# Pooling as products with banded matrices, a native fp32 output product, half of the first modulation tiles on TensorE, and another order of ScalarE's work, in the head of a four-chain fp32 kernel

## The diff under test

Four things. (1) Of the four first modulation tiles the second and the fourth are no longer summed on VectorE but are native products of TensorE with silu(c) as a stationary of one column (`ada_row`); ScalarE copies the row out, and TensorE turns it. The first activations are modulated and split in two halves (channel blocks 0 to 3 of both token tiles, then 4 to 7), and `z_qk` waits for each half where it reads it. (2) ScalarE splits `z_n` tiles 1 and 2 ahead of the Silu of the convolution. (3) In the even mixer the pooled quarter is produced in natural layout, and mean minus value is a product with banded matrices that come from HBM (`e_mean`, 12 native products of 128x128 by 128x128); the mixer's other operands are read by VectorE straight from the banks. (4) `e_out` is a native fp32 product without splits, with the pooled rows of its weight first; `e_b`, the gate, comes last before it. The four bank copies of `x_v0` go from VectorE to ScalarE, and the keys of both layers share one buffer.

```diff
 def make_plan():
     p.add("bias_rows")
+    p.add("ada_r1", taker="scalar")
     p.add("T0", 4)
+    p.add("ada_r3", taker="scalar")
     p.add("ada", taker="scalar")
...
-    p.add("x_v0", 4)
+    p.add("x_v0", 4, "scalar")
     p.add("T4", 4)
-    p.add("e_z", 8)
+    p.add("e_pv", 2)
+    p.add("e_u", 2)
+    p.add("e_mean", 2)
+    p.add("e_c", 2)
     p.add("e_pool", 2)
+    p.add("e_b", 2)
     p.add("e_out", 4)
...
-    return not (stage.startswith("ada") or "." in stage or stage in ("x_k1", "x_v1") or stage == "merge" and i % 8 == 7)
+    return not (stage.startswith("ada") or "." in stage or stage in ("e_out", "x_k1", "x_v1") or stage == "merge" and i % 8 == 7)
...
-            po.wait_ge(S_("ada_summed"), 3 * PARTS)
+            po.wait_ge(S_("ada_summed"), 2 * PARTS)
...
-            po.dma_start(e_inv.rearrange("p a b -> p (a b)"), io["pool_inv"]).then_inc(S_("inv_in"), 16)
+            po.dma_start(e_mat.rearrange("p a b -> p (a b)"), io["pool_mat"]).then_inc(S_("mat_in"), 16)
...
 # TensorE
-            norm_T(0)
+            def ada_row(i):
+
+                bank = claim(f"ada_r{i}")
+                for part in range(PARTS):
+                    w = raw(tile_no[f"ada_r{i}"], part)
+                    for j in range(2):
+                        k = 2 * part + j
+                        mm = pe.matmul(bank[0:1, :], stat(620 + k, 1), w[:, j, :], start=k == 0, stop=k == KD - 1)
+                    mm.then_inc(pe_filled if part == PARTS - 1 else S_("part_used"), 1)
+
+            pe.wait_ge(S_("silu_c"), 1)
+            ada_row(1)
+            ... (the 16 transposes of T0, by halves)
+            ada_row(3)
...
-            pe.wait_ge(S_("h0T_split"), 4)
-            transposed("z_qk", 2)
+            for n in range(2):
+                product(tile_no["z_qk"] + n, [two_blocks("z_qk", 2 * n + j, 2 * P * j) for j in range(2)], None,
+                        ready=None if n else "h0T_split")
...
-            transposed("e_z", 4)
-            pe.wait_ge(S_("pooled_ready"), 1)
+            natural("e_pv", 1)
+            transposed("e_u", 1)
+            pe.wait_ge(S_("mat_in"), 16)
+            after(pe, "e_pv", 1)
+            for i in range(2):
+                bank = claim("e_mean", i)
+                for b in range(2):
+                    g = 2 * i + b
+                    x = [e_pvn[:, t, g * P:(g + 1) * P] for t in range(NT)]
+                    pe.matmul(bank[:, b * S:b * S + P], x[0], e_mat[:, 3 * g, :], start=True, stop=True)
+                    pe.matmul(bank[:, b * S + P:(b + 1) * S], x[0], e_mat[:, 3 * g + 2, :], start=True, stop=False)
+                    mm = pe.matmul(bank[:, b * S + P:(b + 1) * S], x[1], e_mat[:, 3 * g + 1, :], start=False, stop=True)
+                mm.then_inc(pe_filled, 1)
+            transposed("e_c", 1)
+            after(pe, "e_mean", 1)
             ... (the 4 products with pool_w, as before)
+            transposed("e_b", 1)
             after(pe, "e_pool", 1)
-            pe.wait_ge(S_("e_split"), 2)
-            natural("e_out", 2)
+            for n in range(2):
+                fills = [("e_out", 2 * n + t, [(slice(0, BLK), slice(0, BLK), cols_at(t * P, P), False)]) for t in range(NT)]
+                for part in range(PARTS):
+                    if n == 0 and part == 2:
+                        after(pe, "e_b", 1)
+                    product(tile_no["e_out"] + n, fills, e_yT, part)
 # ScalarE
             high("z_n")
+            high("z_n", i=1)
+            high("z_n", i=2)
 
             act.wait_ge(S_("conv_ready"), 1)
             step(act.activation(qkT, qkT, ACT.Silu), "qk_ready")
-            high("z_n", i=1)
-            high("z_n", i=2)
...
-            high("e_z", 0, 3)
+            high("e_pv", 0, 3)
             high_T("T4")
-            high("e_z", 3)
-            for i in range(1, 4):
-                high("e_z", i=i)
-            high("e_out", 0, 2)
-
-            act.wait_ge(pe_filled, plan.mark("e_z", 7))
-            for b in range(2):
-                act.wait_ge(S_("e_yT_ready"), b + 1)
-                high_S(e_yT[:, 4 * b:4 * b + 4, :], 4 * b)
-            high("e_out", 2)
-            high("e_out", i=1)
+            for i in range(4):
+                n, t = i // 2, i % 2
+                take(x_vs[0][:, t, n * BLK:(n + 1) * BLK], "x_v0", i)
+            high("e_pv", 3)
+            for stage in ("e_u", "e_c", "e_b"):
+                high(stage)
 # VectorE
-            for i in range(1, 4):
-                sum_ada(i)
+            sum_ada(1)
...
+            modulated(0)
+            modulated(1)
+            split_h0(0)
+            split_h0(1)
+            modulated(2)
+            modulated(3)
+            split_h0(2)
+            split_h0(3)
...
-            take_mem_values(0)
             split_T("T4")
-            (the pooling: 10 shifted sums, 10 edge copies, 4 scalings, 4 subtractions, over four groups)
+            for t in range(NT):
+                step.free(v.tensor_copy(e_pvn[:, t, :], filled(v, "e_pv", t)), "e_pv", t)
+            take_blocks("e_u", 2, e_u)
+            take_blocks("e_mean", 2, e_pool)
...
+                step.free(v.tensor_tensor(e_cu[:, b, 2:], filled(v, "e_c", i).rearrange("p (b t) -> p b t", b=2), e_u[:, b, :],
+                                          ALU.mult), "e_c", i)
             (the convolution, 12 instructions, as before)
-            split_S(e_yT[:, 0:4, :], 0, "e_split")
             (the scaled copies of e_pool, as before)
-            split_S(e_yT[:, 4:8, :], 4, "e_split")
+            for i in range(2):
+                b = slice(2 * i, 2 * i + 2)
+                step.free(v.tensor_tensor(e_yT[:, 4 + 2 * i:6 + 2 * i, :], filled(v, "e_b", i).rearrange("p (b t) -> p b t", b=2),
+                                          e_y[:, b, :], ALU.mult), "e_b", i)
             add_to_x("e_out")
```

More of the change, by code:

```diff
@@ L254, in tiles_in_order @@
 def tiles_in_order():
-    t = [("ada", i) for i in range(4)]
+    t = [("ada", 0), ("ada_r1", 0), ("ada", 1), ("ada_r3", 0)]
     t += [("z_qk", 1), ("z_qk", 3)] + [("z_n", 2 * i + 1) for i in range(5)]
@@ L262, in tiles_in_order @@
     t += [("down", i) for i in range(6)] + [("x_k0", 1), ("x_k0", 3), ("x_v0", 1), ("x_v0", 3)]
-    t += [("e_z", 2 * i + 1) for i in range(4)] + [("e_out", 1), ("e_out", 3)]
+    t += [("e_pv", 1), ("e_u", 1), ("e_c", 1), ("e_b", 1), ("e_out", 1), ("e_out", 3)]
     for c, (l, _) in enumerate(CHAINS):
@@ L372, in build @@
         memT = area(0, KD, S)
-        e_z = area(2048, 16, S)
+        e_pvn = area(2048, NT, 512)
+        e_u = area(3072, 4, S)
+        e_y = area(4096, 4, S)
         e_cu = area(6144, 4, S + 2)
-        e_pv = area(7176, 4, S + 16)
-        e_t = area(8264, 2, S + 16)
         e_pool = area(8808, 4, S)
-        e_inv = area(9832, 4, S)
-        e_yT = area(10856, 8, S)
+        e_mat = area(9832, 12, P)
+        e_yT = area(11368, 8, S)
         HT = area(2048, KD, P)
@@ L444, in build @@
         c_rep = gain[:, 0, :].rearrange("p (k n) -> p k n", k=KD)
-        x_kT1 = sb("x_kT1", [P, 8, S])
-        x_kTs, x_vs = [area(12928, 8, S), x_kT1], [area(14976, NT, D), area(0, NT, D)]
+        x_kT1 = sb("x_kT", [P, 8, S])
+        x_kTs, x_vs = [x_kT1, x_kT1], [area(14976, NT, D), area(0, NT, D)]
         mem_in = area(15368, NT, D)
@@ L506, in build @@
             if stage == "ada":
-                used.append([("ada_summed", PARTS * n + part + 1) for part in range(PARTS)])
+                used.append([("ada_summed", PARTS * i + part + 1) for part in range(PARTS)])
                 continue
@@ L703, in _ @@
             load_gain(6)
-            low("e_z")
-            low("e_out")
+            low("e_pv")
+            low("e_u")
+            low("e_c")
+            low("e_b")
             for c, (l, t) in enumerate(CHAINS):
@@ L730, in raw, with product @@
                 return wait_landed(pe, n, part).rearrange("p (k n) -> p k n", k=2)
-            def product(n, fills, act, one=None):
+            def product(n, fills, act, one=None, ready=None):
                 if one in (None, 0):
@@ L742, in product @@
                 for part in range(PARTS) if one is None else [one]:
+                    if ready:
+                        pe.wait_ge(S_(ready), part // 2 * 2 + 2)
                     if act is None:
@@ L922, in _ @@
             pe.wait_ge(S_("const_in"), 16)
-            norm_T(0)
+            def ada_row(i):
[9 more added lines that the diff above has]
+            for i in range(4):
+                g, t = i // 2, i % 2
+                pe.wait_ge(S_("h_ready"), t + 1)
+                bank = claim("T0", i)
+                for j in range(4):
+                    mm = pe.transpose(bank[:, j * P:(j + 1) * P], H[:, t, (4 * g + j) * P:(4 * g + j + 1) * P], ident)
+                mm.then_inc(pe_filled, 1)
+            ada_row(3)
             bank = claim("ada")
             for i in range(4):
-                pe.wait_ge(S_("ada_summed"), PARTS * (i + 1))
+                if i % 2:
```

(70 more changed lines are left out.)

## What the kernel has to compute

```python
c_act = silu(c)                                  # (1, 1024)
mod = c_act @ ada_w + ada_b                      # (1, 6144)
sh1, sc1, g1, sh2, sc2, g2 = split(mod, 6)
h = rms_norm(x, norm1_g) * (1 + sc1) + sh1
z = h @ w_in + b_in                              # q, k first (conv, silu), then v, o, attention q, k, v

def short_conv_pool_mixer(h, w_in, conv_w, pool_w, pool_scale, w_out):
    u, gate_c, gate_b, pv = split(h @ w_in, (512, 512, 512, 512))
    z = causal_depthwise_conv3(gate_c * u, conv_w)
    y_a = gate_b * z
    for gi, w in enumerate((2, 4, 8, 16)):       # groups of 128 columns
        mean = (cs[:, 1:, sl] - cs[:, lo, sl]) / cnt      # causal mean over the last w tokens
        groups.append(mean - pv[..., sl])
    y_b = einsum('bsgc,gcd->bsgd', pooled, pool_w) * pool_scale
    return concatenate([y_a, y_b], -1) @ w_out
```

## Baseline

| what | value |
|---|---|
| time, median of 3 runs | 2464.88 us (2464.68 to 2465.12) |
| the profiled execution: its own time / its span | 2470.63 us / 2468.5 us |
| busy PE, DVE, ACT, POOL | 85%, 58%, 32%, 39% of the span |
| granted TensorE clock, mean | 0.955 |
| chain that ended last, by engine | PE 51%, DVE 26%, DMA 15%, ACT 4% |
| W_lo on POOL (L667), one of 512 KB | 2450 ns mean, x160 |
| W_hi on ACT (L1280), one of 512 KB | 1058 ns mean, x160 |
| native fp32 product, 128x128 by 128x512 (L846, three groups) | 603 to 627 ns mean |
| one of the split products, 128x128 by 128x256 (L758) | 289 ns mean; a busy PE stretch of 10 us holds 85 of them at full clock |

### Its profile

The page is one execution under the profiler, slowest core; times in us unless marked ns, Lnnn a source line. Parts: engine busy times, 40 slices in busy tenths (PEclk is TensorE's granted clock), DMA queues, the critical chain, the costliest instruction groups (busy, mean ns, idle before and its releaser), DMA issues.

```text
span 2468.5 us, 26155 instructions
## 1 busy us (share of the span) xinstructions
PE 2107.3 (85%) x8926; PEld 1356.1 (55%) x8926; DVE 1442.3 (58%) x3722; ACT 794.1 (32%) x1833; POOL 970.3 (39%) x693
## 2 busy tenths in 40 slices
PE   3899979998967789998789999988999998777776
PEld 3764759987856656653235655454565545433322
DVE  6354242126741876735576975568597656867755
ACT  1332234344311232323334243323334332333332
POOL 2630547788720223233433233322323332244442
PEclk9899989999979899999999999998999999899999
DMA  8446545556525899999999999999999999699997
GB/s 331 136 155 204 168 151 162 167 174 192 171 74 176 330 357 420 375 385 424 425 369 421 392 423 420 421 378 360 421 394 396 420 421 418 256 425 410 412 425 305
DMA packets 144374, 793.93 MB, mean 322 GB/s; under 512 B 16024, under 2 KB 18200, under 8 KB 77680
## 3 DMA queue, kind: packets, MB, share of 16 engines
q0 software_dynamic: 75792, 546.99, 54.1%
q1 hardware_dynamic: 68304, 245.22, 28.1%
q10 hardware_dynamic: 144, 0.05, 0.0%
HBM read 791.13 MB, written 1.06 MB: 321 GB/s over the span
## 4 chain that ended last, share of the span: by engine, by line
PE 51%; DVE 26%; DMA 15%; ACT 4%; issue 2%; POOL 1%; DVEq 0%; SPq 0%; ACTq 0%; POOLq 0%
PE banks L846 17%; PE banks L758 14%; PE banks L878 10%; DMA rows_b<-in_uv,p_eid 7%; DMA rows_c<-in_uv,p_eid 6%; DVE arena L1678 3%; PE banks L1028 2%; DVE rows_c L2110 2%; DVE rows_b L2110 2%; DVE arena L2110 2%; PE banks L915 2%; DVE arena L1684 2%; DMA W<-in_weights 2%; ACT arena L1333 2%; DVE st L1684 1%
## 5 line engine op out<-in xcount | busy, mean ns | idle before, releaser
L667 POOL TENSOR_TENSOR W_lo<-W,W_hi 128x1024 fp32r<-128x1024 f32 x160 | 391.1, 2450 | 189.4 <-ACT W_hi L1280 188.9
L846 PE MATMUL banks<-arena 128*128 128x512 f32 x768 | 369.5, 619 | 97.2 <-ACT arena L1339 96.8
L714 POOL DMA_INDIRECT arena<-in_uv,p_eid x192 | 215.2, 1121 | 602.0 <-PE banks L846 496.0
L846 PE MATMUL banks<-rows_b,arena 128*128 128x512 f32 x768 | 357.5, 603 | 41.4 <-ACT arena L1339 41.4
L1331 ACT ACTIVATE arena<-arena 128x2 f32<-128x2 f32 x256 | 52.1, 203 | 861.9 <-DVE arena L1684 860.9
L714 POOL DMA_INDIRECT rows_b<-in_uv,p_eid x192 | 216.3, 1127 | 275.5 <-PE banks L846 266.0
L2110 DVE SCALAR_TENSOR_TENSOR rows_b<-rows_b,H 128x1024 f32<-128x1024 f32 x192 | 233.1, 1224 | 150.9 <-DMA rows_b<-in_uv,p_eid 149.8
L2110 DVE SCALAR_TENSOR_TENSOR arena<-arena,H 128x1024 f32<-128x1024 f32 x192 | 233.0, 1226 | 112.4 <-DMA arena<-in_uv,p_eid 110.0
L846 PEld LDWEIGHTS banks<-arena 128*128 128x128 f32 x768 | 143.0, 196 | 279.6 <-issue 156.4
L846 PE MATMUL banks<-rows_c,arena 128*128 128x512 f32 x512 | 246.9, 627 | 52.1 <-ACT arena L1339 52.0
L846 PEld LDWEIGHTS banks<-rows_b,arena 128*128 128x128 f32 x768 | 144.3, 193 | 223.5 <-issue 163.3
(11 more groups left out here) (276 smaller groups left out, 2902.2 us busy)
## 6 DMA issues: line engine op xcount, KB each, us to landing
W<-in_weights SPq DMA_DIRECT2D x440, 512.0 KB
gain<-in_rows SPq DMA_DIRECT2D x7, 512.0 KB
gain<-in_rows POOLq DMA_DIRECT2D x6, 512.0 KB, 5.1
arena<-in_keys SPq DMA_DIRECT2D x3, 1024.0 KB, 9.5
arena<-in_uv,p_eid POOLq DMA_INDIRECT x192
rows_b<-in_uv,p_eid POOLq DMA_INDIRECT x192
arena<-in_rows POOLq DMA_DIRECT2D x1, 2048.0 KB, 17.3
rows_c<-in_uv,p_eid POOLq DMA_INDIRECT x128
```

Source lines behind the costliest of these rows:

```text
L667: po.tensor_tensor(W_lo[:, slot, :], W[:, (PARTS * n + part) % RAW_RING, :], W_hi[:, slot, :].bitcast(F32), ALU.subtract).then_inc(S_("lo_ ...
L714: po.indirect_dma_start(rows[slot], None, io[f"uv{l}"], bass.IndirectOffsetOnAxis(ap=p_eid[:, t, j:j + 1], axis=0))\
L846: mm = pe.matmul(banks[:, plan.bank(f"p_v{c}", b), :], diag[:, n % DIAGS, :], rows[slot][:, D + b * BLK:D + (b + 1) * BLK], start=j == 0, ...
```

## Timing with the edit

The edit saved 1.0% of the run time.

| | before | after |
|---|---|---|
| time, median | 2465.0 us (2464.68 to 2466.4, 4 runs) | 2441.98 us (2434.45 to 2444.49, 4 runs) |
| ratio | | 0.990, 95% interval 0.9879 to 0.9922 |
| the profiled execution: its own time / its span | 2470.63 / 2468.5 us | 2434.45 / 2432.7 us |

The change makes the kernel 23 us faster (the interval is 19 to 30 us), where 47 were forecast. So a milestone of these two traces can be compared within a stage, but not the spans.

What follows compares the result with a forecast made beforehand. The prediction took TensorE standing still behind VectorE in two stretches, the head and the even mixer, as what the change acts on: 2465 - 23 - 24 = 2418 us, range 2406 to 2432.

Steps and rivals of the forecast that it cites:

- 23 us from the head: Start of the kernel: 12 us from an earlier `z_qk` start plus 11 us from the removed W_lo wait.
- 24 us from the even mixer: Even mixer: VectorE's 35 us of pooling go off the path, so `e_out` ends about 704 us instead of 728.
- a native product of 128x512 takes about 0.6 us, so `e_out` takes 19 us: Even mixer's output: 32 native products of about 0.6 us each, 19 us, against 24 us measured before.
- the row products keep up with the loads, so the modulation column is done near 33 us and `z_qk` starts near 40.5: Head: loads (8 MB at some 400 GB/s) set the vector's end, near 33 us instead of 40; 12 us gained.
- the wait for W_lo goes, with the half clock behind it: 11 us: Head: TensorE's 8.2 us wait for W_lo, from ScalarE standing at the Silu, goes, with about 3 us of half clock.
- The other terms of the even mixer's sum: Even mixer from 634 us: 46 us of input products and 5 of small ones, ahead of 19 of output.
- The second wait of `z_qk`: Head: `z_qk`, started on the first half of the activations, waits once more for the second half, some 1 us.
- The 2 us from the copies moved off VectorE: Even mixer: copies leaving VectorE gain perhaps 2 us more, beside the 24 us.
- The strongest rival: Native products and later Silu bring new waits, gather-bound chains give back the rest: near 2470 us; slower had chance 0.01.

## Looking back

### Why the prediction missed: the hole was closed, but the head gave a quarter and the output product cost more

The forecast was 2418 us with a range to 2432; measured are 2442 us, 23 us faster instead of 47. The forecast had 23 us from the head (the modulation vector, `z_qk` and `z_n`) and 24 us from the even mixer. The direction and the places were right. The measured gain is the head's 5 us (two modulation tiles and ScalarE's order changed alone: ratio 0.9978) and the even mixer's 19 us (it alone: 0.9924). **The main cause of the gain is VectorE's pooling leaving TensorE's way: the 22 us in which TensorE had almost nothing (682 to 704 us) are gone.** The shortfall of 24 us has three causes, by the traces of some 9, 10 and 7 us, together a little over it.

1. *The step "a native product of 128x512 takes about 0.6 us, so `e_out` takes 19 us" failed.* The figure was the mean duration of one record. One native product leaves two records, 0.43 us apart: the 32 products of `e_out` are 64 records and take 27.6 us. That is 0.86 us each, against 0.68 us for the three passes of a split product (records 0.227 us apart). This costs 9 us of the forecast. The count of a group would have told it: in the kernel before, the 32 native products of `x_v1` were 64 records and took 28.8 us. With `e_out` split again the kernel took 2441.8 us, the same as with the change; so the native product bought about what its longer time cost, and the mixer's gain is that of the pooling made as products. (Reading the other operands straight from the banks was not tried apart from it.)

2. *The step "the row products keep up with the loads, so the modulation column is done near 33 us and `z_qk` starts near 40.5" failed; it started at 50.9.* That is 2.3 us earlier than before where 12 were forecast. The row products did not keep up: all of the first row tile had landed by 18.0 us, and TensorE read it from 14.3 to 24.0 us. The ring's slots came free late, the weight loads waited 5.1 us for the row products between 20 and 26 us, and their rate fell from 409 to 252 and 266 GB/s. Even at the faster pace the 8 products of a tile are 16 records 0.43 us apart, 6.9 us, against some 5.1 us for 2 MB at 409 GB/s (both worked out from those rows). The last row product ended at 35.7 us, and 16 small products that turn the column (32 records) took another 4.0 us that the sum had left out: 39.65 us. Then ScalarE's stream had two weight splits, which wait for loads, ahead of the copy of the column (4.0 us), and VectorE's small addition was caught by GpSimd's subtraction (2.27 us instead of 0.17). With the copy moved ahead of the splits `z_qk` started at 46.9 us. The row loads of GpSimd's queue (biases and gains) delayed the last tile only a little: issued after the column was done, the last part landed 1.5 us earlier and the column came 0.5 us earlier, TensorE reading without a wait from 29.3 to 34.6 us. That the slow reading of the first row tile is what made the last one late is read from the waits; no run changed it.

3. *The step "the wait for W_lo goes, with the half clock behind it: 11 us" failed; it brought 4.2 us.* This is read from the start of `z_qk` to the rope, VectorE's additions right behind `z_n`: 81.4 us, and 85.6 with the two tiles' splits put back behind the Silu. The earlier splits set GpSimd to work while VectorE convolves, and six multiply-adds then took 11.04 us instead of 2.46. The convolution ended at 112 instead of 97 us, the Silu behind it as well, and the next tile's splits, which still stand behind the Silu, made TensorE wait 4.1 us, with a granted clock of 0.80 from 120 to 125 us behind it. The wait was halved and moved. With the splits put back, the multiply-adds took 2.45 us and the wait was 7.1. The Trainium skill ("SBUF — State Buffer", Terms) says that VectorE and GpSimd arbitrate for a port pair that is held exclusively for a whole instruction, "the loser fully blocks". The trace agrees: an addition of 128x16 that starts at 43.91 us, 0.1 us behind a GpSimd subtraction of 2.33 us, takes 2.27 us and ends with it, and of the six multiply-adds in 11.04 us four took 2.61 to 2.62 us, as long as a subtraction, and two 0.47 to 0.48.

The other terms of the even mixer's sum held. The input products and the small ones of the mixer took 50.2 us (624.6 to 674.8) in the profiled execution of the change, and 51.8 in the four other kernels with the new mixer and the native `e_out`, against 51 in the sum, with 2.7 us for the 12 banded products where 3 were forecast. The second wait of `z_qk`, put at 1 us, did not appear. The 2 us from the copies moved off VectorE appeared in the one profiled execution of the change and in none of the other kernels with the new mixer: from the norm ahead of the mixer to its split activations 29.5 us in that one, 31.2 to 31.4 in the others, 31.6 before. The strongest rival, that the chains give back what is gained, was not borne out: the chains took 1723 to 1728 us in all seven kernels that have part or all of the change, and 1733 us in an execution of the old kernel that was itself 5.6 us above its median.

### What to carry to other kernels

Price a matmul by the distance of its records, or by a group's busy time over the number of its products, never by the mean duration of one record; a native fp32 product is two records here. Before an engine's work is moved earlier to end a wait, look at what runs beside it then: a GpSimd subtraction that was brought next to VectorE work on two SBUF operands slowed it fourfold here, and the wait came back behind the next thing in the same stream. In an in-order stream a copy on the critical path belongs ahead of work that waits for a load.

### What the runs showed of the hardware

The row products (one column stationary, 512 moving) ran 0.85 us apart for their first seven records, from 14.3 us, and 0.43 us apart from 19.9 us on. The distance changed by the ratio of the clock's two levels, though the granted clock of the stretch from 10 to 20 us reads 1.00. The trace has no clock record before 19.6 us, and the column reads 1.00 where it has none. In all six kernels with row products the pace doubled at the first clock record, wherever that lay (18.2 to 20.2 us), so the first products ran at the 1.2 GHz level. The time of a native product hardly fell with the width of its stationary: one column or 128, the records were 0.43 us apart at the faster pace. And one program's times spread more than expected: thirteen runs of the old kernel on one chip from 2460.8 to 2468.8 us, ten with the head alone from 2454.0 to 2465.3 us, so that one profiled execution is 5 to 8 us off its median and the times told nothing of parts worth under 4 us, where the traces did.
